# One program for the own stage and the state stage of a hybrid RWKV-7 and convolution kernel

**Profiler page.** How to read it: one execution, slowest core, us unless ns; L and a number is a source line. 1 busy time by engine, 2 the same in 40 slices (tenths; PEclk the granted TensorE clock), 3 DMA queues, 4 the chain that set the end, 5 groups by cost and what they waited for, 6 DMA issues and landing times.

```text
span 1354.6 us, 68655 instructions; the slowest of 8 cores (1330.9 to 1354.6 us)
## 1 busy us (share of the span) xinstructions
PE 1219.9 (90%) x30884; PEld 1080.0 (80%) x30884; DVE 867.3 (64%) x1965; ACT 718.8 (53%) x1676; POOL 598.4 (44%) x880
## 2 busy tenths in 40 slices
PE   3989755999999999999999999998999999998897
PEld 3978755888888888888888888897888898986563
DVE  3896245675867676766657565667666667655542
ACT  4223223665666666565556565666666566534421
POOL 1534226635353646454544545353536364441211
PEclk8989967998999999999999999999999999998999
DMA  5524221101010101020101011011111111006001
GB/s 150 177 67 162 75 69 63 37 33 47 23 66 4 66 4 66 4 66 4 66 4 66 4 66 35 35 35 35 35 35 65 36 52 49 4 10 228 3 24 40
DMA packets 20626, 71.41 MB, mean 53 GB/s; under 512 B 3568, under 2 KB 4208, under 8 KB 18288
## 3 DMA queue, kind: packets, MB, share of 16 engines
q1 hardware_dynamic: 20336, 67.04, 14.6%
HBM read 61.79 MB, written 5.24 MB: 49 GB/s over the span
## 4 chain that ended last, share of the span: by engine, by line
PE 59%; DVE 11%; ACT 8%; issue 5%; POOL 2%; DMA 1%; SPq 1%; DVEq 0%; ACTq 0%; POOLq 0%
PE b_acc L1686 25%; PE b_bank L1790 5%; PE b_bank L1805 5%; PE b_bank L1774 5%; DVE b_X_V L1545 3%; PE b_bank L1852 2%; ACT b_xT L867 2%; PE b_acc L1717 2%; PE b_bank L1876 2%; PE b_acc L1705 2%; PE b_bank L1818 1%; PE b_bank L1890 1%; PE b_bank L1992 1%; ACT b_k_mod L985 1%; PE b_bank L1909 1%
## 5 line engine op out<-in xcount | busy, mean ns | idle before, releaser
L1686 PE MATMUL b_acc<-b_x_hi,b_w_hi 128*128 128x256 f32 x1152 | 341.4, 296 | 18.9 <-DVE b_x_lo L1267 17.1
L1686 PE MATMUL b_acc<-b_x_hi,b_w_lo 128*128 128x256 f32 x1152 | 341.5, 296 | 0.5 <-issue 0.5
L1686 PE MATMUL b_acc<-b_x_lo,b_w_hi 128*128 128x256 f32 x1152 | 341.0, 296 | 0.0
L1686 PEld LDWEIGHTS b_acc<-b_x_hi,b_w_hi 128*128 128x128 f32 x1152 | 222.9, 194 | 26.1 <-DVE b_x_lo L1267 17.3
L1686 PEld LDWEIGHTS b_acc<-b_x_hi,b_w_lo 128*128 128x128 f32 x1152 | 222.6, 193 | 5.0 <-issue 0.5
L1686 PEld LDWEIGHTS b_acc<-b_x_lo,b_w_hi 128*128 128x128 f32 x1152 | 222.8, 193 | 4.6
L902 ACT ACTIVATE b_keep<-b_raw,b_mu 128x256 f32<-128x256 f32 x144 | 73.2, 509 | 286.5 <-DVE b_raw L1355 285.4
L1133 POOL COPY b_carry<-b_raw 128x1 f32<-128x1 f32 x144 | 34.8, 242 | 305.4 <-ACT b_raw L903 304.7
L1201 POOL TENSOR_TENSOR b_k_mod<-b_k_mod,b_mix 128x512 f32<-128x512 f32 x32 | 40.8, 1274 | 174.8 <-DVE b_log_W L1522 171.6
L1355 DVE TENSOR_TENSOR b_raw<-b_acc,b_rs 128x256 f32<-128x256 f32 x144 | 60.1, 417 | 89.7 <-PE b_acc L1686 84.2
L1790 PEld LDWEIGHTS b_bank<-b_U,b_L_T 32*32 32x32 f32 x8192 | 82.0, 106 | 34.0 <-issue 11.1
(11 more groups left out here) (219 smaller groups left out, 2893.2 us busy)
## 6 DMA issues: line engine op xcount, KB each, us to landing
b_xT<-in_xT_seen SPq DMA_DIRECT2D x16, 1024.0 KB, 4.8
b_xT<-in_x_seen SPq DMA_DIRECT2D x15, 1024.0 KB, 5.4
a_w<-in_w_units SPq DMA_DIRECT2D x20, 512.0 KB, 6.4
b_mix<-in_w_prefix SPq DMA_DIRECT2D x8, 576.0 KB, 5.7
b_ow<-in_w_out SPq DMA_DIRECT2D x4, 1024.0 KB, 11.4
a_xT<-in_xT_own SPq DMA_DIRECT2D x4, 544.0 KB, 8.7
own_mix<-a_mix SPq DMA_DIRECT2D x8, 256.0 KB, 2.0
b_x_own<-in_x_own SPq DMA_DIRECT2D x1, 2048.0 KB, 19.6
```

The costliest lines, as they stand in the source:

```text
L1686: last = pe.matmul(pj[g % 2], w[:, kb, cs], x[:, m % 2, kb], start=kb == 0 and n == 0, stop=kb == KB - 1 and n == 2)
```

**Old kernel.**

| what | value |
| --- | --- |
| time, median of 3 | 1359.01 us (1354.32 to 1364.12) |
| profiled execution | 1356.39 us, span of its slowest core 1354.6 us |
| PE / DVE / ACT / POOL busy | 1219.9 / 867.3 / 718.8 / 598.4 us |
| span and mean granted clock of the cores | 1330.9 to 1354.6 us, 0.945 to 0.969 |
| 160 to 165 us | PE busy 1.97 of 5.00 us |
| 165 to 170 us | every engine 0.00 of 5.00 us |
| 170 to 175 us | PE 0.00, DVE 0.04, ACT 0.20 of 5.00 us |

**Task.**

```python
h = rmsnorm(x, pre_g[l])
p = h @ w_in[l]                                     # 1024 x 3712
ps = token_shift(p[..., :N_SHIFT], mu_shift[l])     # p + (previous token - p) * mu
r, k, v, z_r = (ps[..., i * D_RWKV:(i + 1) * D_RWKV] for i in range(4))
...
o = wkv7_scan(rh, split_heads(decay), kh, vh, kk, split_heads(a))
o = group_norm_heads(o, ...)
y_rwkv = (o + bonus) * silu(z_r)
u, gt, z_c = ...                                    # 512 channels each
c = causal_depthwise_conv(u * sigmoid(gt), dw_w[l], dw_b[l])     # 31 taps
y_conv = silu(layer_norm(c, ...)) * silu(z_c)
out = concatenate([y_rwkv, y_conv]) @ w_out[l]
x = x + rmsnorm(out, post_g[l])
```

**Change tried.** Both stages become one program without a meeting of the engines between them and without the clearing of semaphores; each engine runs its own-stage work and then its state-stage work in order. Buffers of the own stage that had their own room lie over buffers of the state stage, and its PSUM tiles are the banks of the later ring. The state stage's constants are loaded in four transfers just after the second weight unit (before: 17 transfers at the state stage's start). The high part of the first block, its squares and its roots are made beside the last units of the own stage. The first two projected units of the state stage run their products with the high part of x first, those with the low part after. The taps are four a unit instead of six, the weight slabs of the state stage come in two groups of four successive units instead of every second unit, and the square root's table is asked for once at the start.

```diff
-def clear_after(nc, sems):
-    with nc.Block() as block:
-        @block.sync
-        def _(sp):
-            for one in sems:
-                sp.sem_clear(one)
...
+PREFIX_LOADED = (2, 3, 4, 5, 9, 10, 11, 12)
+PREFIX_HIGH = (4, 5, 6, 7, 11, 12, 13, 14)
+PREFIX_LOW = (5, 6, 7, 8, 12, 13, 14, 15)
-TAPS_A_UNIT = 6
+TAPS_A_UNIT = 4
...
-        pj = ps("a_pj", [P, 2, 2, 512])
-        pss = ps("a_ss", [P, 2, 512])
+    pj = first.banks[:, 0:4].rearrange("p (b h) t -> p b h t", b=2)
+    pss = first.acc
...
@@ own stage, SyncE
             sp.dma_start(small[:], inp["own_consts"]).then_inc(c_loaded, 16)
+        sp.dma_start(first.shapes[:, P:], inp["consts"][:, P:]).then_inc(first.c_loaded, 16)
+        sp.dma_start(first.small[:], inp["state_consts"]).then_inc(first.c_loaded, 16)
+        sp.dma_start(first.lup[0:LORA, :], inp["w_up"][0]).then_inc(first.c_loaded, 16)
+        sp.dma_start(first.lup[LORA:P, :], inp["a_up"][0]).then_inc(first.c_loaded, 16)
             for o in range(2, units):
                 weights(o)
-                for kb in prefix_after(o, 2):
+            for kb in prefix_at(o, PREFIX_LOADED):
                     prefix(kb)
...
             sp.wait_ge(plo_ready, KB)
             sp.dma_start(first.x0, inp["x_seen"][0:RB, :].rearrange("(j p) d -> p j d", p=P)).then_inc(first.n_loaded, 16)
-            store(units - 1)
-            for b in range(2):
-                sp.wait_ge(mix_stored[b], 16 * ((len(OWN_SHIFTED) + 1 - b) // 2))
+        for o in range(units - 4, units):
+            store(o)
...
@@ own stage, ScalarE
+        act.activation(eps[:, 1:2], eps[:, 0:1], ACT.Sqrt)
...
+            if o == units - 5:
+                act.wait_ge(first.x_loaded, 16)
+                act.activation(first.xhi[:, 0], first.xt[:], ACT.Copy).then_inc(first.hi_ready, 1)
+            if o == units - 3:
+                act.wait_ge(first.n_loaded, 16)
+                for j in range(2):
+                    act.activation(first.x0[:, j], first.x0[:, j], ACT.Square, accum_out=first.ss[:, 0, j:j + 1]).then_inc(first.ss_ready, 1)
...
@@ own stage, VectorE
+            if o == units - 2:
+                v.wait_ge(first.ss_ready, 2)
+                v.wait_ge(first.c_loaded, 16 * 4)
+                ss = first.ss
+                ch.link(v.tensor_scalar(ss[:, 0], ss[:, 0], 1.0 / D, RMS_EPS, MUL, ADD))
+                rsqrt_small(v, ch, ss[:, 0], ss[:, 1], ss[:, 2])
+                for j in range(2):
+                    v.tensor_scalar(first.diag[:, j], cst("ident"), ss[:, 1, j:j + 1], None, MUL).then_inc(first.rs_ready, 1)
...
@@ state stage, GpSimd
+        pool.wait_ge(first.own_filled, own_units)
+        pool.wait_ge(first.own_mixed, len(OWN_SHIFTED))
             pool.memset(S[:], 0.0).then_inc(zeroed, 1)
...
@@ state stage, VectorE
+        v.wait_ge(hi_ready, 1)
+        v.wait_ge(first.own_filled, own_units)
+        v.tensor_tensor(xlo[:, 0], xt[:], xhi[:, 0].bitcast(F32), SUB).then_inc(lo_ready, 1)
             v.memset(W[:], 1.0).then_inc(setup, 1)
...
-            v.wait_ge(hi_ready, 1)
-            v.tensor_tensor(xlo[:, 0], xt[:], xhi[:, 0].bitcast(F32), SUB).then_inc(lo_ready, 1)
...
@@ state stage, TensorE
+            if s == first_slot + 2:
+                pe.wait_ge(hi_ready, 1)
+                for o in range(2):
+                    yield from unit(0, o, (0, 2), 0, 1)
+                pe.wait_ge(lo_ready, 1)
+                for o in range(2):
+                    yield from unit(0, o, (1,), 0, 1)
...
-            early = projections(first_slot + 2)
-            for _ in range(2 * 3 * KB):
-                next(early)
+        pe.wait_ge(first.own_mixed, len(OWN_SHIFTED) - 1)
+        for s in slots[:3]:
+            slot(s)
+        pe.wait_ge(first.own_mixed, len(OWN_SHIFTED))
             pe.wait_ge(setup, 3)
             pe.wait_ge(zeroed, 1)
-            for s in slots:
+        for s in slots[3:]:
                 slot(s)
...
@@ hybrid_kernel
-        first = First(nc, ctx)
-        with ExitStack() as own:
-            own_phase(nc, shapes(own, OWN_CONSTS, "own"), inp, mix_dram, first)
-        state_phase(nc, shapes(ctx, STATE_CONSTS, "state"), inp, mix_dram, yc_dram, first, out)
+        first = First(nc, ctx, place)
+        state = state_phase(nc, ctx, inp, mix_dram, yc_dram, first, out)
+        own = own_phase(nc, ctx, inp, mix_dram, first)
+        block = ctx.enter_context(nc.Block())
+
+        @block.sync
+        def _(sp):
+            own[0](sp)
+            state[0](sp)
...
```

More of the change, by code:

```diff
@@ L171, in rsqrt_small @@
         pass
[L174 to L188, removed]
 def bc(col, n):
@@ L222, in placed @@
             return tensor("b_" + name, shape, dt)
+        sem = lambda name: ctx.enter_context(nc.semaphore(name))
+        width = sum(n for _, n in place.values())
+        self.shapes = tensor("shape_consts", [P, width])
+        self.small = tensor("b_consts", [P, NU + (len(RATES) + 3) * NP])
+        self.lup = placed("lora_up", [P, DR])
         self.fixed = tensor("fixed_consts", [P, FIXED])
@@ new lines, in state_phase, with kept_at @@
+    sb = lambda name, shape, dt=F32: ctx.enter_context(nc.sbuf_tensor(f"{tag}_{name}", shape, dt))
+    ps = lambda name, shape, dt=F32: ctx.enter_context(nc.psum_tensor(f"{tag}_{name}", shape, dt))
+    sem = lambda name: ctx.enter_context(nc.semaphore(f"{tag}_{name}"))
+    blocks = tiles // 2
+    first_own = BEFORE // TT
+    first_slot, last_slot = -4, tiles + 1
+    slots = range(first_slot, last_slot + 1)
+    NU = len(PREFIX_UNITS)
+    at = {}
+    def kept_at(name, shape, dt=F32):
+        at[name] = (nc.sbuf_base + 31) // 32 * 32
+        return sb(name, shape, dt)
@@ new lines, in later @@
+    def later(name, shape, over_, skip=0, dt=F32):
+        return nc.alloc_sbuf_tensor_at(f"{tag}_{name}", shape, dt, offset=at[over_] + skip)
+    at.update(first.at)
+    whi, wlo, xt, mix = first.whi, first.wlo, first.xt, first.mix
+    x_loaded, n_loaded = first.x_loaded, first.n_loaded
+    xhi, ss, diag, rsb = first.xhi, first.ss, first.diag, first.rsb
+    xlo = kept_at("x_lo", [P, 2, KB, RB], F32R)
+    xn = xt[:].rearrange("p (j k) t -> p j (k t)", j=2)
+    raw = kept_at("raw", [P, 2, RB])
@@ new lines, in state_phase @@
+    keep = kept_at("keep", [P, 2, RB])
+    past = raw
+    carry = sb("carry", [P, 2, NU])
+    small, lup = first.small, first.lup
+    mu = small[:, 0:NU]
+    vec = small[:, NU:NU + len(RATES) * NP].rearrange("p (k b) -> p k b", b=NP)
+    rkc = small[:, NU + len(RATES) * NP:NU + (len(RATES) + 1) * NP]
+    gn = small[:, NU + (len(RATES) + 1) * NP:].rearrange("p (k b) -> p k b", b=NP)
+    mq = sb("1_mu", [P, NU])
+    acc = ps("acc", [P, 2, 512])
+    pj = [acc[:, b, 0:RB] for b in range(2)]
@@ new lines, in state_phase @@
+    S = sb("S", [P, NP, HD])
+    banks = ps("banks", [P, RING, 512])
+    bank = [banks[:, b] for b in range(RING)]
+    first.at.update(at)
+    first.acc, first.banks = acc, banks
+    ring = Ring([(name, s) for s in slots for name in slot_steps(s, tiles, first_own)], bank,
+                [sem(f"filled{b}") for b in range(RING)], [sem(f"drained{b}") for b in range(RING)])
+    c_loaded = first.c_loaded
+    conv_ready, csum_ready, cmean_ready, ccen_ready = sem("conv_ready"), sem("conv_summed"), sem("conv_mean"), sem("conv_centred")
@@ new lines, in state_phase, with mixed_units @@
+    pg_loaded, xres_loaded = sem("post_g_loaded"), sem("x_own_loaded")
+    acc_filled, out_squared, out_scaled = sem("acc_filled"), sem("out_squared"), sem("out_scaled")
+    out_ready, last_ready, stored = [sem(f"out_ready{ct}") for ct in range(2)], sem("last_ready"), [sem(f"out_stored{b}") for b in range(2)]
+    setup, vch, ech, pch = sem("setup"), sem("vchain"), sem("echain"), sem("pchain")
+    n_consts = 4
+    def mixed_units(unit, n, count):
+        first = PREFIX_UNITS.index(unit)
+        return mix[:, n // 2 % 2, first:first + count, n % 2 * TT:(n % 2 + 1) * TT]
@@ new lines, in level_runs, with own_tile, own_cols, out_bank @@
+    def level_runs(s):
+        return 0 <= s < tiles
+    def own_tile(n):
+        return first_own <= n < tiles
+    def own_cols(u):
+        return slice(u * TT, (u + 1) * TT)
+    out_slot = first_own + 2
+    def out_bank(u):
+        if u < OWN_TILES - 1:
+            return [acc[:, ct] for ct in range(2)]
+        return [ring[(f"out{ct}", tiles)][:] for ct in range(2)]
+    def units_in(s):
+        m = (s + 2) // 2
+        if not 0 <= m < blocks:
+            return []
+        return [(m, o) for o in (range(0, NP + 1) if s % 2 == 0 else range(NP + 1, NU))]
@@ new lines, in steps_due, with units_due, mixed_by, wait_mixed @@
+    def steps_due(s, point):
+        return math.ceil(len(units_in(s)) * 3 * KB * sum(FILL_SHARES[:point + 1]) / sum(FILL_SHARES) - 1e-9)
+    def units_due(s, point):
+        before = steps_due(s, point - 1) // (3 * KB) if point else 0
+        return units_in(s)[before:steps_due(s, point) // (3 * KB)]
+    def mixed_by(n, last_unit):
```

(275 more changed lines are left out.)

2662 lines of the change are left out of this document (1168 added, 1494 removed).

**Outcome.** Faster: a run takes 2.6% less time than it did.

The changed kernel takes 1329.16 us (median of 4, 1324.18 to 1343.89) where the kernel before takes 1358.49 (median of 4, 1354.32 to 1364.12). The ratio is 0.9743, with a 95% interval of 0.9692 to 0.9794, or about 35 us of 1358. It is taken without the two runs of the changed kernel in which one die was held at a lower clock; the median has them in it. The profiled execution took 1331.65 us, its slowest core 1329.9 us.

What follows compares the result with a forecast made beforehand. The prediction took a handover between the stages, not any engine's rate, as the bound where the change acts. Handover 24 us, taps 3 and early table one gave 1359 - 28 = 1331 us, range 1321 to 1342.

Steps and rivals of the forecast that it cites:

- The main cause: Handover from own to state stage: first scaling at about 168 to 169 us instead of 192.65, 24 us sooner.
- the idle 17.12 us of TensorE: After the last own product, ending at 161.97 us, TensorE idles 17.12 us until the first block's low part is there.
- the late constants: State stage start: VectorE waits for the last constant, landing at 186.12 us; the first projected unit is scaled at 192.65.
- the last mix: End of own stage on VectorE: stays after the change, ending at 162.73 + 0.75 = 163.48 us.
- the 2.29 us of the low part: First block's low part, behind the last mix: stays after the change, 2.29 us, so 165.8 us.
- the column setup: VectorE, beside the first unit's 8 low products: some 2 us, estimated out of the 6.5 us between 186.12 and 192.65.
- the table asked for early: Own stage: asking for the table early gains one us.
- the term for the taps: Own stage, VectorE full from 60 to 100 us (39.89 of 40): four taps a unit ease that, 3 us.
- Nothing lost behind: State stage: its start is a chain across all engines, so earlier work shifts everything behind it, with little lost.
- The way to no gain: Transfers crowd start weights, engines wait for first block's rows, state stage's first blocks soak up the rest: 1360 us; within 1%: 0.05.
- The sum: Whole kernel: 1359 - 28 = 1331 us, with little lost behind; faster by over 1%: 0.94.

**Why the prediction was right, and which of its terms were mis-sized.**

**The main cause.** The stretch between the last product of the own stage and the first scaled unit of the state stage fell from 30.0 us to 6.2 by the median core (to 6.2 or 6.3 on every core), by 23.8 us of the 32 that the first scaled unit comes earlier. The forecast had it: 24 us, from the idle 17.12 us of TensorE and the late constants. What would remain was built from the last mix, the 2.29 us of the low part and the column setup, and it remained (5.9 us on core 5 from the end of the last product, where about 6 to 7 were forecast).

**What the stretch was made of** was not in the forecast, which took the meeting of the engines and all around it as one block. No single term is most of it. Taken from the kernel before, one at a time: the last store of the own stage ahead of a 1 MB load gave 4.7 us, one transfer of shape constants instead of 15 gave 4.1, no clearing of semaphores with its second meeting 2.9. Given back to the changed kernel: the first block and the constants prepared late cost 7.9 us, the meeting of the engines alone 3.0, and both together 7.7. So the meeting as such is hardly a cost; what stood in front of it (a store that the stage had to wait for) and behind it (issues and preparation in a row) was. The sum 6.2 + 7.7 + 2.9 + 4.7 + 4.1 is 25.6 of 30.0 us. This sum assumes that the prices add up, and the two on the changed kernel did not: 7.9 and 3.0 alone, 7.7 together. Each price is also no surer than some 0.7 us, since the handover of the kernel before moved by that much (30.7 against 30.0) when only the taps of the own stage were changed. The low part of the last weight slab, 1.41 us on VectorE behind the last mix of the kernel before and early in the changed one, is a part of what is missing; it was not tried alone, and the other 3 us are not told apart.

**The own stage** was forecast 4 us shorter (3 for four taps a unit, 1 for the table asked for early) and became 8.1 us shorter by the median core. The mechanism was right and the term for the taps was mis-sized, too small by half: four taps a unit, put alone into the kernel before, ended the stage 6.1 us sooner, and six taps put back into the changed kernel ended it 7.4 us later. The gain repeats: four kernels with six taps and the old order ended the stage at 160.9 to 162.1 us, four with four taps and the new order at 153.0 to 154.6. The forecast read 60 to 100 us only, with 3.7 us of idle time. The kernel before had a further wait of 2.5 us on VectorE at 110 to 115 us, and behind each pause TensorE also ran at a lower clock. Core 5 of the kernel before, where TensorE waited 3.1 us for VectorE's gate product at 85 to 95 us:

```profile
85.00:90.00 5.00, 3.42 (x15) 2.44 (x13) 5.00 (x6) 0.60 (x1) 1.75 (x1) 1.00 0.72 235
90.00:95.00 5.00, 3.48 (x8) 2.81 (x9) 5.00 (x6) 2.20 (x2) 2.50 (x1) 0.58 0.23 93
95.00:100.00 5.00, 5.00 (x18) 3.91 (x17) 5.00 (x8) 0.00 (x0) 0.00 (x0) 0.74 0.00 0
```

The same core after the change, all of it at full clock:

```profile
85.00:90.00 5.00, 5.00 (x24) 3.99 (x23) 5.00 (x6) 1.66 (x2) 2.07 (x1) 1.00 0.30 96
90.00:95.00 5.00, 5.00 (x23) 4.03 (x22) 4.86 (x8) 1.43 (x2) 0.32 (x1) 1.00 0.48 178
```

In these 10 us it ran 47 matmuls instead of 23. Core 5 is one of the better cores, however, and the mechanism was not used up. From 60 to 150 us TensorE waited 2.0 to 7.8 us for VectorE before (6.5 by the median core) and still up to 3.5 us after (2.6 by the median core). On four cores this is one wait of 2.3 to 3.0 us for the convolution's gate products, with a clock of 0.50 to 0.84 in the 5 us behind it, as on core 3:

```profile
PE b_banks L537 <- DVE b_conv_silu_z L503: 2.6, 1, 2.6
```

```profile
95.00:100.00 5.00, 2.44 (x11) 1.69 (x10) 5.00 (x5) 0.60 (x1) 1.56 (x1) 0.92 0.00 0
100.00:105.00 5.00, 5.00 (x12) 3.94 (x13) 5.00 (x9) 0.62 (x1) 0.00 (x0) 0.50 0.95 346
```

On cores 2 and 5 it is a new wait, for VectorE's mix, which neither the kernel before nor the one with four taps alone has for more than 0.2 us; three of the other kernels in the new arrangement have it too. On core 5:

```profile
PE b_banks L537 <- DVE a_mix L509: 3.3, 5, 0.8
```

Spread thinner, the taps last longer, and from 119 to 141 us VectorE has the low parts of the late weight slabs (1.4 us each) between them and right ahead of the mix. It is busy for 19.96 of 20.00 us from 120 to 140 us, and TensorE for 17.60, where it had 20.00 before.

The table asked for early was forecast at 1 us and was not tried alone. The first product of the own stage came 0.7 us sooner in the profiled execution of the changed kernel, and 1.2 by the medians of the five kernels in the old arrangement and the five in the new one (29.6 and 28.3 us).

**Nothing lost behind**, the step on which the whole sum hung, held: from the first scaled unit to the last there are 1015.9 us before and 1015.0 after, where the median of the five kernels in the old arrangement is 1015.1 and that of the five in the new one 1017.2, so that a loss of 2 us would not be seen. The start of the state stage is a chain across the engines, and it moved as a whole.

**The way to no gain** that was named was that the transfers brought forward crowd the weights at the start, and that the engines wait in the last own units for the first block's rows. The first part did not occur: the first product came sooner, not later. The second did occur, but in idle time: ScalarE waited for these rows on seven of the eight cores, for 1.0 to 4.6 us (4.59 on core 5), and on cores 2 and 5 its share of the last mix but one started only when the squares were done. TensorE was not held up by it: from 145 to 155 us it was busy for all 10 us on core 5, and for 19.55 of 20.00 us from 140 to 160.

**The sum.** 28 us were forecast, 1331 us. The median is 1329.16, within the range of 1321 to 1342; by the ratio the gain is 35 us, and by the moments in the traces 32. The forecast was right in direction and main term and short by the own stage. One more thing hides in the profiled executions: two cores of each had a granted clock of 0.81 from 45 to 150 us. In the changed kernel, cores 0 and 1 ended the own stage at 161.5 and 161.0 us where the six others ended it at 150.2 to 154.7, and so show none of its gain; in the kernel before, cores 2 and 3 ended it at 163.3 and 164.4. By the six other cores of each, the own stage became 8.8 us shorter (161.0 to 152.3).

**What to carry to other kernels.**

Where two stages meet, list what each engine waits for on either side of the boundary before blaming the barrier: here two stages in two programs cost 0 to 3 us as such, and a last small store behind a large load, a row of small transfers issued one by one, and preparation that needed nothing from the other stage were worth 4.7, 4.1 and 7.9 us. Issue what a stage's end must wait for ahead of what only the next stage wants, load small constants in few transfers, and prepare the next stage's first block in units in which the engines are idle. Spread side work over a stage so thin that it never holds TensorE: on core 5 of the kernel before, a pause of 3.1 us had a clock of 0.58 and 0.74 in the 5 us stretches in and behind it. And look what the thinner work runs into where it now ends: here VectorE was busy for 19.96 us from 120 to 140 us, where it had been for 5.76.

**What the runs showed of the hardware that was not expected.**

- On core 5 a 256 KB store that takes 2.0 us alone took 6.2 us to landing when it was issued 0.44 us after a 1 MB load from the same engine; ahead of the load SyncE waited 0.4 us for it instead of 5.8.
- SyncE needed about 0.47 us for each issue, 7.03 us for 15 transfers of shape constants of 1 to 64 KB, more than the 3.28 us that the last transfer took to land.
- A pause of TensorE of 2.4 us, for the meeting alone, was followed by a clock of 0.67 in the 5 us stretch on core 5 and of 1.00 on core 0, there also in the 5 us behind; the five waits of at most 0.8 us each that the changed kernel has late in its own stage were followed by none (clock 1.00 from 120 to 140 us). Between the two levels, 1.2 and 2.4 GHz, such a stretch is a mean.
- In five of the ten profiled executions two neighbouring cores (0 and 1, 2 and 3, 4 and 5, or 6 and 7) had a granted clock of 0.81 from 45 to 150 us, in two of them (the changed kernel, and that with the block prepared late) with no wait of more than 0.2 us in it. On core 0 of the changed kernel it was 0.81 in each stretch of 15 us between 45 and 150. The Trainium skill ("TensorE: Matmul & The Clock Gate", "Seeing it yourself") names a limiter that holds a whole die at 13/16 of the clock while three of its cores run dense matmuls. The value agrees with the 0.81 here, but in the profiled execution of the changed kernel only two cores of the four showed it; the other two had 1.00 and 0.97 from 45 to 150 us.
- With four taps alone the eight cores had a granted clock of 0.90 to 0.92 from 45 to 150 us though TensorE had no pause in that stretch longer than 0.2 us on core 5. The two cores of each such pair had the same value. What held it was not found.
